# A gated-conv layer on eight cores: four more outputs begun in the first phase, engine programs in a written-out order

### What is the reference?

```python
def rmsnorm(x, g):
    return x * lax.rsqrt(jnp.mean(x * x, axis=-1, keepdims=True) + RMS_EPS) * g

def short_conv_mixer(h, w_in, w_conv, w_out):
    b_gate, c_gate, xh = jnp.split(h @ w_in, 3, axis=-1)
    return (b_gate * causal_dwconv(c_gate * xh, w_conv)) @ w_out

def conv_ffn(h, w_up, w_conv, w_down):
    u, g = jnp.split(h @ w_up, 2, axis=-1)
    return (jax.nn.silu(causal_dwconv(u, w_conv)) * g) @ w_down

# x (1, 2048, 1024), c (1, 1024), all float32; inner width of the FFN 2816; 3 taps
mod = silu(c) @ ada_w + ada_b                       # ada_w (1024, 6144)
sh1, sc1, gt1, sh2, sc2, gt2 = jnp.split(mod, 6, axis=-1)
h = rmsnorm(x, ln_mix_g) * (1.0 + sc1) + sh1
x = x + gt1 * short_conv_mixer(h, sc_in, sc_conv, sc_out)
h = rmsnorm(x, ln_ffn_g) * (1.0 + sc2) + sh2
x = x + gt2 * conv_ffn(h, ffn_up, ffn_conv, ffn_down)
```

### What was edited?

Units 0 to 5 now hold, for k = 0 to 5, a tile each of outputs 8, 9, 10, 11, 0, 1, 2, 3, and all six are multiplied raw. The sums of outputs 8 to 11 over those k are copied from banks 4 to 7 to SBUF (save_part). Units 6 to 8 hold outputs 4 to 7 for k = 0 to 5, units 9 and 10 outputs 0 to 7 for k = 6 and 7, and unit 11 the last two k of outputs 8 to 11, whose saved sums are put back into PSUM by a matmul with the identity. The raw units are 0 to 5 and 20, instead of 6, 7, 8, 17, 20 and 22. Loads, and the programs of ScalarE and VectorE up to the 40th step, are written out one by one; three ada blocks are summed ahead of the mean of squares. TensorE's spare products before its first unit are 12, 49 and 11 instead of 14, 9 and 8.

```diff
-RAW_UNITS = (NK - 2, NK - 1, NK, 17, 20, 22)
+EARLY = 6
+WHOLE = NK // 2
+PARTS = (8, 9, 11, 10)
+FIRST_OUTS = (8, 9, 10, 11, 0, 1, 2, 3)
+U_REST = EARLY
+U_LATE = U_REST + (NK - WHOLE) * EARLY // TILES
+U_PARTS = U_LATE + NK - EARLY
+RAW_UNITS = (0, 1, 2, 3, 4, 5, 20)
...
         def _(sp):
-            for k in range(NK):
-                load_ada(2 * k)
-                load_ada(2 * k + 1)
-                if k == 0:
-                    sp.dma_start(cols[:], cols_in).then_inc(const_loaded, 16)
-                load_weights(k)
+            load_ada(0)
+            load_ada(1)
+            sp.dma_start(cols[:], cols_in).then_inc(const_loaded, 16)
+            load_weights(0)
+            load_weights(1)
+            load_weights(2)
+            load_ada(2)
+            load_ada(3)
+            load_ada(4)
+            load_weights(3)
+            load_ada(5)
+            load_weights(4)
+            load_ada(6)
...
+            def save_part(i):
+                o = TILES + i
+                act.wait_ge(part_done, i + 1)
+                act.activation(part(o), ps[:, WHOLE + i, 0:in_columns(o)], ACT.Copy).then_inc(part_saved, 1)
...
         def _(dve):
...
             for i in range(1, NK // 2 + 1):
                 add_pair(i)
-            dve.wait_ge(const_loaded, 16)
+            add_up(0)
+            add_up(1)
+            add_up(2)
+            make_bias(0)
+            make_bias(1)
             take_mean(0)
...
-            dve.wait_ge(cond_made, 1)
-            for k in range(NK):
-                add_up(2 * k)
-                add_up(2 * k + 1)
...
+            add_up(3)
+            add_up(4)
+            make_xr(0)
+            make_xr(1)
+            make_xr(2)
+            add_up(5)
...
         def _(pe):
-            warm_up(14)
+            warm_up(12)
             pe.wait_ge(squares_added, NK // 2)
             sum_squares(0, 0, True, True)
-            warm_up(9)
+            warm_up(49)
             spread_rstd(0)
-            warm_up(8)
+            warm_up(11)
             pe.wait_ge(cond_made, 1)
...
+            for k in range(EARLY):
+                pe.wait_ge(raw_loaded[k], 16)
+                pe.wait_ge(h_made, k + 1)
+                for tile, o in enumerate(FIRST_OUTS):
+                    bank = o if o < WHOLE else WHOLE + o - TILES
+                    if k == 0 and bank == RSTD:
+                        pe.wait_ge(rstd_copied, 1)
+                    last = k == EARLY - 1 and o >= TILES
+                    op = raw_product(k, bank, o, k, tile, last)
+                    if last:
+                        op.then_inc(part_done, 1)
+                    elif tile == TILES - 1:
+                        op.then_inc(w_used, 1)
+            for i in range((NK - WHOLE) * EARLY):
+                o, k = WHOLE + i // EARLY, i % EARLY
+                n, tile = U_REST + i // TILES, i % TILES
+                if i == 0:
+                    pe.wait_ge(h_ready, EARLY)
+                if tile == 0:
+                    take_unit(n)
+                if k == 0:
+                    pe.wait_ge(part_saved, o - WHOLE + 1)
+                op = in_product(n, o, k, tile, k == 0, False)
...
+            for k in range(EARLY, NK):
+                n = U_LATE + k - EARLY
+                take_unit(n)
+                pe.wait_ge(h_ready, k + 1)
+                for o in range(TILES):
+                    op = in_product(n, o, k, o, False, False)
...
+            take_unit(U_PARTS)
+            for i, o in enumerate(PARTS):
+                pe.wait_ge((c_copied, m_made, y_made)[(o - BANKS) % 3], (o - BANKS) // 3 + 1)
+                pe.matmul(ps[:, o % BANKS, 0:in_columns(o)], ident[:], part(o), start=True, stop=False)
+                for k in range(EARLY, NK):
+                    in_product(U_PARTS, o, k, 2 * i + k - EARLY, False, 2 * i + k == EARLY)
```

More of the change, by code:

```diff
@@ L110, in mixer_step @@
 def mixer_step(o):
-    return max(TILES - 1, o) + 1
+    return max(U_PARTS if o < TILES else U_PARTS + 1, o + 1)
 OPEN = 3
@@ L135 @@
 LAST_STEP = UNITS
+FIRST_STEP = U_PARTS + 2
+WIDER = U_OUT + 2
 def split_until(s):
-    if s < TILES:
-        return NK + 1
-    return min(UNITS, s + 4 + (s > TILES))
+    if s < FIRST_STEP:
+        return FIRST_STEP + 3
+    return min(UNITS, s + 4 + (s >= WIDER))
 def splits_at(s):
     return [n for n in range(split_until(s - 1), split_until(s)) if n not in RAW_UNITS]
-LEAD = 3
+LEAD = 2
+TWICE = (15, 18, 20)
+MIDDLE = sorted(list(range(FIRST_STEP, U_UP + 2)) + list(TWICE))
+assert len(MIDDLE) == 3 * NK
 def ada_step(j):
@@ L245, in x_squares, with in_cut, in_columns @@
             return work[:, i * PAIR:(i + 1) * PAIR]
+        def in_cut(o):
+            return slice(HALO, N1) if o % 3 == 2 else slice(0, N1)
+        def in_columns(o):
+            return N2 if o % 3 == 2 else N1
         def h_in(k):
@@ L261, in y, with part @@
             return ring(2 * Y_RING, k % Y_RING, N2)
+        def part(o):
+            return {8: y(2), 9: c_copy(3), 10: m(3), 11: y(3)}[o][:, 0:in_columns(o)]
         def z(f):
@@ new lines, in _ @@
+            load_weights(0)
[8 more added lines that the diff above has]
+            load_ada(6)
+            load_ada(7)
+            load_ada(8)
+            load_ada(9)
+            load_ada(10)
+            load_weights(5)
+            load_ada(11)
+            load_ada(12)
+            load_weights(6)
+            load_weights(7)
@@ new lines, in _ @@
+            load_ada(13)
+            load_weights(8)
+            load_ada(14)
+            load_ada(15)
+            load_weights(9)
+            load_weights(10)
+            load_weights(11)
+            load_ada(16)
+            load_ada(17)
+            load_weights(12)
+            load_weights(13)
+            load_weights(14)
+            load_ada(18)
+            load_weights(15)
+            load_weights(16)
+            load_ada(19)
+            load_weights(17)
+            load_weights(18)
@@ new lines, in _ @@
+            load_ada(20)
+            load_weights(19)
+            load_weights(20)
+            load_weights(21)
+            load_ada(21)
+            load_ada(22)
+            load_ada(23)
+            load_ada(24)
+            load_ada(25)
+            load_ada(26)
+            load_weights(22)
+            load_weights(23)
+            load_weights(24)
+            load_weights(25)
+            load_ada(27)
+            load_weights(26)
+            load_weights(27)
+            load_weights(28)
@@ new lines, in _ @@
+            load_weights(29)
+            load_ada(28)
+            load_ada(29)
+            load_ada(30)
+            load_ada(31)
+            load_ada(32)
+            load_weights(30)
+            load_ada(33)
+            load_ada(34)
+            load_weights(31)
+            load_weights(32)
+            load_weights(33)
+            load_weights(34)
+            load_ada(35)
+            load_ada(36)
+            load_ada(37)
+            load_ada(38)
+            load_weights(35)
+            load_ada(39)
@@ L372, in _ @@
+            load_weights(36)
+            load_weights(37)
+            load_weights(38)
+            load_weights(39)
+            load_weights(40)
+            load_weights(41)
+            load_weights(42)
+            j = 40
+            for n in range(43, UNITS):
                 load_weights(n)
-                while j < len(ADA_BLOCKS) and ada_step(j) <= max(n, NK + LEAD) - LEAD:
+                while j < len(ADA_BLOCKS) and ada_step(j) <= n - LEAD:
                     load_ada(j)
@@ L521, in _ @@
             act.activation(cond[:].rearrange("p (b n) -> p b n", b=2), ps[:, 0:2, :], ACT.Silu).then_inc(cond_made, 1)
-            split(0)
+            copy_rstd(0)
+            make_shift(0, 0)
             act.wait_ge(bias_made, 2)
-            for k in range(NK):
[L525 to L545, removed]
+            make_scale(0, 0)
@@ new lines, in _ @@
+            make_first_h(0)
+            make_shift(0, 1)
+            make_scale(0, 1)
+            make_scale(0, 2)
+            make_first_h_hi(0)
+            make_shift(0, 2)
+            make_first_h(1)
+            make_shift(0, 3)
+            make_scale(0, 3)
+            make_first_h(2)
+            make_first_h_hi(1)
+            make_first_h_hi(2)
+            make_first_h(3)
+            make_scale(0, 4)
+            make_shift(0, 4)
+            make_first_h(4)
+            make_first_h_hi(3)
@@ new lines, in _ @@
+            make_first_h_hi(4)
+            make_scale(0, 5)
+            make_shift(0, 5)
+            make_first_h(5)
+            make_first_h_hi(5)
+            split(6)
+            split(7)
+            save_part(0)
+            save_part(1)
+            split(8)
+            save_part(2)
+            save_part(3)
+            make_scale(0, 6)
+            make_shift(0, 6)
+            make_first_h(6)
+            make_scale(0, 7)
+            make_first_h_hi(6)
+            split(9)
+            make_shift(0, 7)
@@ new lines, in _ @@
```

(287 more changed lines are left out.)

89 lines of the change are left out of this document (44 added, 45 removed).

### What did one profiled run look like?

The page is one execution under the profiler, slowest core; times in us unless marked ns, Lnnn a source line. Parts: engine busy times, 40 slices in busy tenths (PEclk is TensorE's granted clock), DMA queues, the critical chain, the costliest instruction groups (busy, mean ns, idle before and its releaser), DMA issues.

```text
span 332.8 us, 7018 instructions; the slowest of 8 cores (317.9 to 332.8 us)
## 1 busy us (share of the span) xinstructions
PE 320.3 (96%) x2440; PEld 311.9 (94%) x2440; DVE 242.5 (73%) x401; ACT 166.3 (50%) x299; POOL 4.8 (1%) x10
## 2 busy tenths in 40 slices
PE   6977999999999999999999999999999999999996
PEld 3866878999999999999999999999999999999996
DVE  0788974799977968899779998679787974434520
ACT  1546544554344546666487666365556563333300
POOL 1200000000000000020000000000000000000000
PEclk9998688888888888888888999999999999999999
DMA  6999999999999999957639886767967468765000
GB/s 157 309 323 338 322 333 300 295 312 320 329 297 291 295 301 341 326 201 242 202 126 282 240 224 211 202 198 234 278 206 244 156 204 242 215 227 118 27 33 16
DMA packets 22645, 79.20 MB, mean 238 GB/s; under 512 B 2513, under 2 KB 3665, under 8 KB 22610
## 3 DMA queue, kind: packets, MB, share of 16 engines
q1 hardware_dynamic: 22610, 78.75, 76.0%
HBM read 77.69 MB, written 1.05 MB: 237 GB/s over the span
## 4 chain that ended last, share of the span: by engine, by line
PE 86%; DMA 6%; SPq 3%; ACT 2%; issue 2%; DVE 1%; ACTq 0%; DVEq 0%
PE ps L861 26%; PE ps L865 26%; PE ps L864 26%; PE ps L873 8%; DMA raw<-weights 6%; SPq L362 2%; PE ps L887 1%; SPq L357 1%; ACT sq L446 1%; ACT w_hi L417 0%; DVE ada L596 0%; ACT h_hi L451 0%; ACT shift L439 0%; SPq L349 0%; PE ps L900 0%
## 5 line engine op out<-in xcount | busy, mean ns | idle before, releaser
L861 PE MATMUL ps<-h_hi,w_hi 128*128 128x260 f32 (+2 forms) x448 | 131.8, 294 | 6.2 <-DVE h_lo L632 6.2
L864 PE MATMUL ps<-h_lo,w_hi 128*128 128x260 f32 (+2 forms) x448 | 130.3, 291 | 0.0
L865 PE MATMUL ps<-h_hi,w_lo 128*128 128x260 f32 (+2 forms) x448 | 130.1, 290 | 0.0
L417 ACT ACTIVATE w_hi<-raw 128x1024 fp32r<-128x1024 f32 x92 | 96.5, 1053 | 44.1 <-PE ps L861 31.2
L655 DVE TENSOR_TENSOR w_lo<-raw,w_hi 128x1024 fp32r<-128x1024 f32 x92 | 111.0, 1218 | 3.6 <-ACT w_hi L417 3.3
L861 PEld LDWEIGHTS ps<-h_hi,w_hi 128*128 128x128 f32 x448 | 90.3, 202 | 7.6 <-issue 7.4
L864 PEld LDWEIGHTS ps<-h_lo,w_hi 128*128 128x128 f32 x448 | 90.4, 202 | 0.2
L865 PEld LDWEIGHTS ps<-h_hi,w_lo 128*128 128x128 f32 x448 | 90.4, 202 | 0.0
L861 PE MATMUL ps<-mid_hi,w_hi 128*128 128x256 f32 (+2 forms) x288 | 83.3, 289 | 0.0
L865 PE MATMUL ps<-mid_hi,w_lo 128*128 128x256 f32 (+2 forms) x288 | 82.5, 286 | 0.0
L864 PE MATMUL ps<-mid_lo,w_hi 128*128 128x256 f32 (+2 forms) x288 | 82.5, 286 | 0.0
(11 more groups left out here) (79 smaller groups left out, 215.8 us busy)
## 6 DMA issues: line engine op xcount, KB each, us to landing
raw<-weights SPq DMA_DIRECT2D x98, 512.0 KB, 6.2
ada<-ada_t SPq DMA_DIRECT2D x48, 512.0 KB, 13.3
x<-x_t SPq DMA_DIRECT2D x2, 520.0 KB, 6.2
out_t<-work SPq DMA_DIRECT2D x8, 128.0 KB, 3.8
cols_sb<-cols SPq DMA_DIRECT2D x1, 77.5 KB, 9.2
work<-c_row SPq DMA_DIRECT2D x1, 4.0 KB
```

What stands on the lines that cost most here:

```text
L417: act.activation(w_hi[:, n % SPLIT, :], raw[:, n % RAW, :], ACT.Copy).then_inc(w_hi_made, 1)
L861: first = pe.matmul(out_cols, hi, v_hi, start=start, stop=False)
L864: pe.matmul(out_cols, hi, v_lo, start=False, stop=False)
L865: op = pe.matmul(out_cols, lo, v_hi, start=False, stop=stop)
```

### How fast was the old version?

| what | before |
|---|---|
| time, median of 2 runs | 335.03 us (334.74 to 335.32) |
| profiled execution: time, span of the slowest core | 334.36 us, 332.8 us |
| spans of cores 0 to 3 | 317.9, 318.9, 320.1, 318.6 us |
| spans of cores 4 to 7 | 332.8, 332.3, 319.5, 318.3 us |
| mean granted clock of cores 4 and 5, and 6 | 0.907, 0.910, and 1.000 |
| TensorE busy (core 4) | 320.3 us, 96% |
| VectorE, ScalarE busy | 242.5 us, 166.3 us |

### Did it help?

Change in run time: -4.1%.

| | before | after |
|---|---|---|
| median of the timed runs | 334.75 us (10 runs, 334.17 to 336.46) | 321.43 us (11 runs, 320.3 to 351.6) |
| ratio after / before | | 0.9587, 95% interval 0.9542 to 0.9632 |
| profiled execution: time, slowest span | 334.36, 332.8 us (core 4) | 320.41, 318.9 us (core 1) |
| TensorE, VectorE, ScalarE busy | 320.3, 242.5, 166.3 us | 310.9, 239.1, 162.8 us |

The kernel is 4.1% faster by the ratio; the medians differ by 13.3 us, and the prediction was 333.0 us. The ratio leaves out runs in which one die was slower than the other, so the run at 351.6 us, with cores 0 to 3 at mean clocks of 0.86 to 0.95, is not in it.

The account below looks back on a forecast made before the run. It took TensorE, busy 96% of the slowest core's span, as the bound. Terms -5.5, +3, +1.3 and +2.2 us, with about 1 us of low-clock loss perhaps not returning, were summed as about -2: 333.0 us, range 327 to 337.

Parts of the forecast that it names:

- I expect that these two stay throttled and set the time: Whole run: cores 4 and 5 stay at the 0.81 clock and set the time; all terms were taken at that clock.
- 320 to 328: Whole run: tail in which the slowest core is throttled for a shorter stretch, giving 320 to 328 us; no separate chance.
- Waits removed: First phase: more TensorE work per ada block removes most of the 6.2 us wait for h_lo, -5.5 us.
- What the wait was for: First phase: TensorE waits because each block needs three 512 KB transfers and DMA engines are 98% busy at 308 GB/s.
- Later start: Before the first product: mean moves from 13.17 to near 17 us, first product from 19.43 to near 22.5, +3 us.
- what was already in flight: Third ada block's load: an unsized deduction from 5 us for 1.6 MB more, putting the mean near 17 us.
- Raw and identity products: Input products: 56 raw instead of 48, at 0.55 us against 0.39 split, +1.3 us; four identity products, +2.2 us.
- the order of the later programs moves nothing: After the first phase: reordering the later programs changes no time, as TensorE doesn't wait there; no size.
- about -2 us: Whole kernel: the stated sum of all terms at the 0.81 clock of cores 4 and 5.

### Why was the prediction wrong?

**The main cause of the measured outcome is TensorE's granted clock, not less work or less waiting.** In the kernel before, two of the eight cores ran at a clock of about 0.81 from 24 to 182 us and took 332.8 and 332.3 us; the six at full clock took 317.9 to 320.1 us. In the kernel after all eight are at full clock and take 317.4 to 318.9 us. Core 4 (0.907) against core 6 (1.000) of one execution of the kernel before, with the same work, is 13.3 us, as much as the measured gain. Why the one program lost the clock in that session and the other kept it stays open.

**The failed step: "I expect that these two stay throttled and set the time".** The prediction worked out what the rearrangement is worth on a core at the 0.81 clock, and took it that cores 4 and 5 would stay at that clock. They didn't. I had the two groups of cores in front of me, took the low clock of the one as given, and gave its end only a tail of the chances ("320 to 328"). The clock was 1.00 on all cores in the profiled run and at least 0.989 in every timed run but one. The table of spans by core already showed two values, about 320 and about 333 us, by whether a pair of cores falls.

**The change in the first phase, at full clock.** Compared on core 6, which kept its clock in both kernels, term by term:

- Waits removed: I put 5.5 us. TensorE waited 8.4 us for h_lo before (7.5 of them behind the first product) and not at all after. The size was nearly right for a core at the low clock (6.2 us), where slower products fill part of the waits.
- What the wait was for: I blamed the transfers, because the DMA engines were 98% busy. What came last was VectorE: it was busy 18.82 of 20 us with two ada sums, one w_lo, one scaling and one h_lo per block, 4.5 us together, and waited only 0.6 us for an ada block. The transfers were close behind (349 GB/s needed, 332 moved). Which part of the change removed the waits isn't shown: raw units need no w_lo, the ada sums no longer stand behind h_lo in VectorE's order, and the later start gives the input 8 us of lead. The first alone isn't enough. With raw units put first in the kernel before and its order kept, the blocks still came every 4.4 us, and VectorE waited 1.36 us in each for ScalarE.
- Later start: I put 3 us (first product near 22.5 us). It was 8.1 us (19.45 to 27.57). VectorE waited 5.07 us for the third ada block, queued behind three weight units, and so the mean came at 21.23 us and not near 17. I had counted 5 us of transfers behind the first unit, at 14.36 us, and taken off "what was already in flight"; the block was there at 19.93 us, so nothing was to be taken off. From the mean to the first product it took 6.3 us as before, and not 5.5.
- Raw and identity products: I put 3.5 us at the low clock. At full clock a raw product is 10.73 us / 24 = 0.45 us and a split one 3 x 0.116 = 0.35 (431 matmuls in the 50 us from 200 us on), so eight raw products in place of split ones and four identities, taken at the price of a raw product, make about 2.6 us.
- Sum: +8.1 - 7.5 + 2.6, less other waits of TensorE (1.6 us before, 0.5 after), is about +2 us. Each old stop costs some 0.2 us more than its recorded wait (around the first, products start at 22.29 and 23.95 us, where 0.12 is usual, and 1.39 is recorded), which takes 1 us off. Measured is +0.5 us where the input products end (103.31 us before, 103.81 after), and -1.4 us over the whole span of the core (319.5 to 318.1). The 1.9 us gained behind that point hold the 0.6 us wait for mid_lo; the rest isn't accounted for. That the order of the later programs moves nothing, as I put it, no run tests by itself.
- The prediction's own sum: its terms, -5.5 + 3 + 1.3 + 2.2, make +1.0 us and not "about -2 us". That the rearrangement is worth little came out, but partly by luck: the wait (5.5 against 7.5 to 8.4 us) and the late start (3 against 8.1 us) were both put too small, and these errors have opposite signs.

**Does the change keep the clock up?** In the session of the result, yes: all runs of the kernel before took 334.2 to 336.5 us, which is the time of its fallen cores, and the kernel after lost the clock in one of twelve, the profiled one included. In another session it was the other way round: the kernel before took 319.79 us with every core at full clock, and the kernel after 339.6 us with all eight at 0.81 from about 35 to 195 us. In a third both lost it on every core, 352.03 and 355.59 us; by its number that is a chip on which the kernel before had kept every core at full clock, at 319.17 us, in an earlier session. So 0.9587 describes the pair of programs in one session and isn't a property of the change. At full clock on both sides (319.2 and 319.8 us before, 321.4 us after, from different sessions) nothing shows a gain; within the two profiles it is the 0.8 us between the averages of the cores at full clock.

**Which part of the program decides** stays open. In a session in which the kernel before took 335.24 us, filling the gaps of its first phase with real products left it at 335.15 us, and starting with raw products left it at 335.05 us: neither alone keeps the clock. There the kernel after with its spare products cut took 338.71 us, and with gaps put in between its first units 343.79, but the unchanged kernel after wasn't run beside them, so the two don't show what their edits do to the clock. The kernel before with gaps filled and 49 spare products (matmuls on ones, ahead of the first unit) kept its clock in two sessions (327.0 us twice), in which the kernel before kept it as well, and lost it in a session in which everything lost it (361.02 us). What differs between the sessions, no run shows.

The Trainium skill, TensorE: Matmul & The Clock Gate, section "Seeing it yourself", describes a peak-current limit that takes TensorE to 13/16 of its clock when three or more cores of a die run dense matmuls. The level agrees: the rows of the fallen cores show 0.81. Its reach doesn't agree with this case: here it took pairs of cores while their neighbours on the die, as busy, stayed at 1.00, and in the result's profile of the kernel after eight dense cores stayed at 1.00. By that rule both kernels would be throttled on every core, and the change would gain nothing from the clock. Of the three sessions in which both kernels ran, one came out so (352 and 356 us).

### What carries over to other kernels?

When spans by core fall into two groups at different granted clocks, the metric is a draw between two values: forecast each value from the cores that show it, put real chances on both, and judge a change by the cores at equal clock. Run the unchanged kernel and the changed one beside every experiment, in more than one session and on more than one chip, before a gain of 4% that goes with the clock is credited to the program. A DMA share of 98% doesn't make transfers the wait that ends last: add up the other engines' work per block first. And add up the terms of a forecast once more before it is written down.

### What did the runs show of the hardware?

- The granted clock of 0.81 sets in some microseconds behind the first real products and mostly lasts 155 to 160 us under full load: 24 to 182 us in the kernel before (first product at 19.4), 35 to 195 us in the kernel after in the session where it fell (first product at 29.0). Then it returns to 1.00 with TensorE as busy as ever. In the session in which both kernels fell (352 and 356 us) it fell again, and cores 0 and 2 of the kernel after stayed at 0.81 from 170 us to 300.
- It comes in pairs of cores (0 and 1, 2 and 3, 4 and 5, 6 and 7), whose mean clocks agree within about 0.01; which pairs fall differs from run to run of one program in one session.
- Within a session the kernel before is always or never throttled: 335.2 us (every one of 7 runs), 319.2 us (none of 7), 319.8 us (none of 7), 352.0 us (every one of 7). The second and the fourth of these have the same chip number.
- A clock lower by 19% costs fp32r products less than that: a 128x260 fp32r matmul starts every 0.133 us at 0.81 and every 0.12 us at 1.00, 11% more. Plain fp32 ones pay more: the same 16 products took 8.78 us on core 4 at 0.81 and 7.50 us on core 6 at 1.00, 17% more. Starts of the kernel before at 0.81 (core 4):

```profile
181.01 0.30 PE L861 MATMUL ps<-h_hi,w_hi 128*128 128x260 f32 x1
181.14 0.30 PE L864 MATMUL ps<-h_lo,w_hi 128*128 128x260 f32 x1
```

and of the kernel after at 1.00 (core 1):

```profile
50.08 0.28 PE L1245 MATMUL ps<-h_hi,w_lo 128*128 128x260 f32 x1
50.20 0.28 PE L1241 MATMUL ps<-h_hi,w_hi 128*128 128x260 f32 x1
```
